# Block attention: masked scores two steps ahead, in a third buffer, with the value products between the score steps

### What is the reference?

```python
def masked_softmax(s, mask):
    s = jnp.where(mask, s.astype(jnp.float32), -1e30)
    return jnp.where(mask, jax.nn.softmax(s, axis=-1), 0.0)
...
        p_s = masked_softmax(jnp.einsum('bgrqd,bgqmd->bgrqm', qb, k_sel), mask_s[:, :, None])
        o_s = jnp.einsum('bgrqm,bgqmd->bgrqd', p_s.astype(v_sel.dtype), v_sel)
...
        p_w = masked_softmax(jnp.einsum('bgrqd,bgkd->bgrqk', qb, k_win), mask_w)
        o_w = jnp.einsum('bgrqk,bgkd->bgrqd', p_w.astype(v_win.dtype), v_win)
        return jnp.stack([o_c, o_s, o_w], axis=-1)
...
    return jnp.einsum('bthdk,bthk->bthd', out, gates).reshape(B, T, H * dh)
```

### What does the change do?

`nprob` gets a third buffer, in space that the compression rows held earlier in the mixer. The masked scores of a unit go to buffer w % 3. Unit 0 scores and masks six steps (0 to 5), and unit w after it the steps 4w+2 to 4w+5: the last two of its own and the first two of unit w+1. On TensorE the first two of these stand ahead of `pair_pv(w - 2)`, the other two behind it and ahead of `pair_turn(w - 1)`. On VectorE all four stand behind `pair_scale(w - 1)`. ScalarE's order is unchanged. The wait that protects the buffer is for the transposes of the unit three earlier instead of two earlier.

```diff
-        nprob = [[view(W0 + 2560 * i + 1280 * e, 1280) for e in range(2)] for i in range(2)]
+        nprob = [[view((W0, W0 + 2560, 2048)[i] + 1280 * e, 1280) for e in range(2)] for i in range(3)]
...
+        def steps_of(w):
+
+            return range(NT * w + 2 if w else 0, min(NT * w + 6, 8 * NT))
...
-                def pair_scores(w):
-
-                    j, win = pair(w)
-                    keys = (m2["ks"], m2["kw"])[win]
-                    for t in range(NT):
-                        step = NT * w + t
+                def pair_scores(steps):
+
+                    for step in steps:
+                        w, t = step // NT, step % NT
+                        j, win = pair(w)
+                        keys = (m2["ks"], m2["kw"])[win]
                         if step >= 2:
                             pe.wait_ge(*ns_m(l, step - 1))
...
                 for w in range(10):
-                    if w < 8:
-                        pair_scores(w)
+                    pair_scores(steps_of(w)[:-2])
...
                     if w >= 2:
                         pair_pv(w - 2)
+                    pair_scores(steps_of(w)[-2:])
                     if 1 <= w < 9:
                         pair_turn(w - 1)
...
-                    if w < 8:
-                        for t in range(NT):
-                            ve.wait_ge(*ns_s(l, NT * w + t + 1))
-                            if w >= 2 and t == 0:
-                                ve.wait_ge(*ns_t(l, 8 * (w - 1)))
...
+                    for step in steps_of(w):
+                        ws, t = step // NT, step % NT
+                        ve.wait_ge(*ns_s(l, step + 1))
+                        if ws >= 3 and t == 0:
+                            ve.wait_ge(*ns_t(l, 8 * (ws - 2)))
```

More of the change, by code:

```diff
@@ L1192, in pair_turn @@
                                 last = pe.transpose(bank[6 + e][:, (t - st) * P:(t - st + 1) * P],
-                                                    nprob[w % 2][e][:, off:off + P], C("ident"))
+                                                    nprob[w % 3][e][:, off:off + P], C("ident"))
                             last.then_inc(ns_t.sem, 1)
@@ L1752, in mixer2 @@
                                 c = 8 * (w % 2) + 4 * e + t
-                                p_ = nprob[w % 2][e][:, PS0[t]:PS0[t] + (t + 1) * P]
+                                p_ = nprob[w % 3][e][:, PS0[t]:PS0[t] + (t + 1) * P]
                                 last = sc.activation(p_, p_, ACT.Exp, bias=small[:, c:c + 1], scale=-1.0,
@@ L2337, in pair_scale @@
                         for t in range(NT):
-                            v = nprob[w % 2][e][:, PS0[t]:PS0[t] + (t + 1) * P]
+                            v = nprob[w % 3][e][:, PS0[t]:PS0[t] + (t + 1) * P]
                             last = ve.tensor_scalar(v, v, small[:, 32 + c + 4 * e + t:33 + c + 4 * e + t], None, ALU.mult)
@@ L2345, in mixer2 @@
                         pair_scale(w - 1)
-                    if w < 8:
-                        for t in range(NT):
-                            ve.wait_ge(*ns_s(l, NT * w + t + 1))
-                            if w >= 2 and t == 0:
-                                ve.wait_ge(*ns_t(l, 8 * (w - 1)))
[L2351 to L2359, removed]
+                    for step in steps_of(w):
[3 more added lines that the diff above has]
+                            ve.wait_ge(*ns_t(l, 8 * (ws - 2)))
+                        ve.memset(small[:, 60 + t:61 + t], 0.0)
+                        for e in range(2):
+                            c = 8 * (ws % 2) + 4 * e + t
+                            n = (t + 1) * P
+                            last = ve.tensor_tensor_reduce(
+                                nprob[ws % 3][e][:, PS0[t]:PS0[t] + n], pair_bank(step, e)[:, 0:n],
+                                mask[:, 4 * P - n:4 * P], op0=ALU.add, op1=ALU.min, scale=-1.0, scalar=3e38,
+                                accum_out=small[:, c:c + 1])
+                        last.then_inc(ns_m.sem, 1)
                 for hd in range(8):
```

### What does the profiler show before the change?

The page is one execution under the profiler, slowest core; times in us unless marked ns, Lnnn a source line. Parts: engine busy times, 40 slices in busy tenths (PEclk is TensorE's granted clock), DMA queues, the critical chain, the costliest instruction groups (busy, mean ns, idle before and its releaser), DMA issues.

```text
span 3360.3 us, 43425 instructions
## 1 busy us (share of the span) xinstructions
PE 3239.6 (96%) x15264; PEld 2498.3 (74%) x15264; DVE 1411.2 (42%) x2550; ACT 737.6 (22%) x1512; POOL 1803.1 (54%) x833
## 2 busy tenths in 40 slices
PE   7899999989999999998999999999999899999997
PEld 6688888868888878874566888877787466688886
DVE  3655430355441233875323445123387532344411
ACT  4310100331100232436301110023243630110001
POOL 4267778427777775000245777777500034577774
PEclk9999999999999999999999999999999999999998
DMA  3122222203222222110122222222211012222221
GB/s 117 45 90 94 94 94 100 70 26 109 94 94 94 90 86 76 45 64 13 51 75 94 96 94 94 94 89 88 76 45 64 13 51 83 86 102 94 94 94 63
DMA packets 71576, 262.96 MB, mean 78 GB/s; under 512 B 8064, under 2 KB 8064, under 8 KB 71296
## 3 DMA queue, kind: packets, MB, share of 16 engines
q1 hardware_dynamic: 71280, 259.53, 22.5%
q10 hardware_dynamic: 144, 1.45, 0.1%
HBM read 258.85 MB, written 2.10 MB: 78 GB/s over the span
## 4 chain that ended last, share of the span: by engine, by line
PE 63%; POOL 15%; issue 14%; DVE 5%; ACT 2%; POOLq 0%; DMA 0%; DVEq 0%; SPq 0%; ACTq 0%
PE bank L590 61%; POOL w_hi L1305 9%; POOL w_lo L1311 6%; PE bank L1192 1%; ACT arena L1765 1%; DVE arena L2355 1%; DVE rope L1808 1%; DVE arena L1811 0%; ACT arena L1754 0%; DVE arena L1808 0%; DVE arena L2167 0%; DVE rope L1811 0%; DVE w_lo L2193 0%; ACT arena L1438 0%; DVE h_lo L1835 0%
## 5 line engine op out<-in xcount | busy, mean ns | idle before, releaser
L1305 POOL TENSOR_TENSOR w_hi<-ring,one 128x1024 fp32r<-128x1024 f32 x406 | 771.8, 1901 | 1471.6 <-DMA ring<-wstream 828.6
L1311 POOL TENSOR_TENSOR w_lo<-ring,w_hi 128x1024 fp32r<-128x1024 f32 x398 | 986.7, 2479 | 31.3
L590 PE MATMUL bank<-h_hi,w_hi 128*128 128x512 f32 x2256 | 912.4, 404 | 4.2 <-DVE h_lo L1835 2.1
L590 PE MATMUL bank<-h_hi,w_lo 128*128 128x512 f32 x2256 | 892.7, 396 | 0.0
L590 PE MATMUL bank<-h_lo,w_hi 128*128 128x512 f32 x2256 | 891.7, 395 | 0.0
L590 PEld LDWEIGHTS bank<-h_hi,w_hi 128*128 128x128 f32 x2256 | 423.2, 188 | 108.0 <-issue 3.9
L590 PEld LDWEIGHTS bank<-h_hi,w_lo 128*128 128x128 f32 x2256 | 425.4, 189 | 105.0
L590 PE MATMUL bank<-act_hi,w_hi 128*128 128x512 f32 (+1 forms) x1296 | 483.6, 404 | 18.2 <-DVE act_lo L2045 9.2
L590 PEld LDWEIGHTS bank<-h_lo,w_hi 128*128 128x128 f32 x2256 | 424.5, 188 | 100.5 <-issue 2.4
L590 PE MATMUL bank<-act_hi,w_lo 128*128 (+1 forms) x1056 | 421.7, 399 | 0.0
L590 PE MATMUL bank<-act_lo,w_hi 128*128 (+1 forms) x816 | 321.9, 395 | 0.0
(11 more groups left out here) (236 smaller groups left out, 2935.6 us busy)
## 6 DMA issues: line engine op xcount, KB each, us to landing
ring<-wstream SPq DMA_DIRECT2D x480, 512.0 KB, 3.5
par<-params SPq DMA_DIRECT2D x5, 656.5 KB, 5.9
x<-xT SPq DMA_DIRECT2D x4, 512.0 KB, 7.9
outT<-h SPq DMA_DIRECT2D x4, 512.0 KB, 2.7
cst<-const ACTq DMA_DIRECT2D x1, 1412.0 KB, 9.2
arena<-pos SPq DMA_DIRECT2D x1, 256.0 KB, 2.6
cst<-const SPq DMA_DIRECT2D x1, 24.5 KB, 2.3
```

The lines of the kernel that those rows point to most:

```text
L590: return pe.matmul(out, lhsT, rhs, start=start, stop=stop)
L1305: return po.tensor_tensor(out, a, one.broadcast_to([P, n]), ALU.mult)
L1311: po.tensor_tensor(pair_[1], raw, pair_[0].bitcast(F32), ALU.subtract).then_inc(done.sem, 1)
```

### How fast was the old version?

| | |
|---|---|
| time, median of 3 runs | 3369.41 us (3369.2 to 3371.22) |
| the profiled execution's own time | 3362.36 us |
| its span | 3360.3 us |
| mean granted TensorE clock | 0.980 |
| PE busy | 3239.6 us (96%) |
| VectorE busy | 1411.2 us (42%) |
| ScalarE busy | 737.6 us (22%) |
| GpSimd busy | 1803.1 us (54%) |

### Did it help?

Change in run time: -0.16%.

The changed kernel takes 3365.87 us (median of 22 runs, 3360.09 to 3375.55); the kernel before takes 3370.39 us over the same number of runs (3363.18 to 3378.78). The ratio is 0.9984, 95% interval 0.9977 to 0.9992. The change is faster by about 5 us, where 19 us were forecast.

A forecast was written before the change was run, and what follows sets the result against it. The prediction saw a loop through all three engines, ScalarE busiest; 7 us from six steady units plus 2 to 3 us from the first two made about 9.5 us a layer, 19 us in two: 3350 us, between 3340 and 3361.

The forecast's parts named there:

- six steady units: Attention loop: each unit falls from 10.06 and 10.13 us to 8.7 to 9.1, 1.2 us less, 7 us over six.
- the first two units: Start of a layer's attention, 26.35 us: masking two steps of unit 1 during unit 0's exponentials saves 2 to 3 us.
- an outcome within 0.2%: Whole kernel: time within 0.2% of the kernel before, chance 0.14, beside faster 0.81 and slower 0.05.
- The idle time that the forecast wanted removed: ScalarE's 0.86 us wait for the first mask before each unit's first exponential goes, plus some 0.3 us at later steps.
- TensorE's next transposes would come no later: Steady unit: TensorE's work before the transposes stays, but no score waits for a mask there; no delay against the exponentials' end.
- The busy time of ScalarE: Steady unit: ScalarE taken as busiest in true work, 8.08 and 8.52 us of 10.06 and 10.13.
- the rest moves up with the attention: After the attention: gates and merge wait for its end and move up with it; no separate size given.
- The way to slower that was named: Steady unit: transposes behind two scores waiting for masks, themselves behind scaling; half a microsecond more a unit, 3377 us; slower 0.05.

### Why was the prediction wrong?

The forecast was 19 us, about 9.5 us in each of two layers: 7 us from six steady units of 1.2 us less each (a unit is one branch of one pair of heads, with four score steps; a layer has units 0 to 7), and 2 to 3 us from the first two units, the head. The kernel became faster by about 5 us, or 0.16%; an outcome within 0.2% had been given a chance of 0.14. In the traces a layer's attention is 2.0 us shorter instead of 9.5: the units up to the transposes of unit 6 gave 3.4 us and not 7, the head gave 4.0, and 5.4 us were lost behind the transposes of unit 6.

**The main cause: the last unit was taken for a unit like the others.** The forecast counted six steady units that gain alike, and did not write out what the order becomes when only two steps are left. In unit 7 the list of steps is 30 and 31 alone. The slice that puts the last two steps behind the value products then takes both, so nothing stands ahead. TensorE does 3 us of value products of unit 5 first, the mask of step 30 comes late, and ScalarE waits 3.23 us for it. From the transposes of unit 6 to those of unit 7 the first layer takes 11.76 us where it took 6.44 before. With these two steps alone moved ahead of the value products, that stretch is 6.44 us again, so as the sixth steady unit it had nothing to give: in the kernel before, too, TensorE has no score step left in it. The kernel then takes 3355.8 us, ratio 0.9964 to the kernel before (0.9950 to 0.9978), against 0.9984 with the change as made. The Trainium skill, page "PSUM — Partial Sum Buffer", section "Engine vs sequencer instructions", says that matrix products start and complete in program order. The trace agrees: the transposes of unit 5 ended before 1606, and the mask that step 30 waits for before 1603, yet TensorE starts on the scores of step 30 only at 1609.13, behind the value products, and VectorE starts the mask of step 30 at 1610.11, after 4.55 us of idle time.

**The delay costs twice, through the clock.** Because ScalarE is late, TensorE stands idle for 3.02 us in the transposes of unit 6. About a microsecond after it resumes, its granted clock falls from 1.00 to 0.50, and the value products of unit 6 take 4.54 us where they took 2.37 before. With the two steps left late and 2.74 us of filler products put into the gap, the clock stayed at 1.00, these value products took 2.38 us, and the stretch fell from 11.76 to 9.19 us. So of the 5.3 us lost there, 2.6 are clock and the rest is the late mask. The Trainium skill, page "TensorE: Matmul & The Clock Gate", section "What's actually happening", says that a gate sets TensorE's clock by how busy the engine has been. The trace agrees, with 1.00 up to the idle stretch and 0.50 from about a microsecond behind it.

**The gain of a steady unit was sized at 1.2 us and is 0.53 us.** The idle time that the forecast wanted removed did go: the first exponential of a unit follows the copies at once, where it waited 0.86 us for its mask before. The step that failed is that TensorE's next transposes would come no later against the end of the exponentials. ScalarE now waits 0.76 us for the first transposes instead. TensorE's run of score steps and value products between two lots of transposes takes 4.94 us in even units and 5.94 us in odd ones without a wait for a mask, and sets the unit together with the transposes and copies. With the last two steps moved ahead, leaving 0.65 us of value products out of every unit made each unit 0.64 to 0.65 us shorter, so that engine is the limit. The busy time of ScalarE, 8.1 to 8.5 us of a 10.1 us unit, was the wrong lower bound: the transposes and copies alternate, and TensorE can't use the time of the copies for its other products, which stand behind the transposes in its order. The busy time of TensorE in the profile before spoke against 1.2 us: 9.12 and 9.23 us of units of 10.06 and 10.13, so by the profile's count only some 0.9 us of idle time, and the change takes no work off it. The one wait of TensorE for a mask, 0.34 us in a unit, went; its waits for copies between the transposes, 0.25 and 0.16 us, stayed. The last full unit, with two score steps less left on TensorE, gained 1.32 us, so the stretches from unit 1 to unit 6 gave 3.4 us a layer and not 7.

**The first two units were sized too low.** 2 to 3 us were forecast; 4.0 and 3.9 us came. The granted clock there rose from 0.74 to 0.85 at the same time, and how much of the gain is the clock's isn't shown: with the same order of work the head took 21.37 us in one execution, at 0.92, and 23.72 us in another, at 0.78.

**That the rest moves up with the attention** fits: the two attentions are 4.0 us shorter in all, and the medians differ by 4.5 us. The way to slower that was named, transposes behind scores that wait for masks, wasn't met in the steady units, where TensorE has no wait for a mask. With all four score steps ahead of the value products, waits for masks do stand ahead of the transposes: 0.29 and 0.74 us of waits, units of 10.87 us, and a ratio of 0.9997 (0.9983 to 1.0012). So putting value products between the score steps is what makes running ahead pay in this kernel.

### What carries over to other kernels?

When work is moved ahead in a pipeline, write out the order of each engine's queue for the first and the last iterations too: an index that is right for full units can put the last piece behind the longest work. Look for the engine whose in-order queue becomes gapless after the change; its run, not the busy time of the engine that was waiting before, is the new bound. Hold a forecast against the busy time of every engine: 8.7 to 9.1 us a unit were forecast where TensorE alone was busy for 9.12 and 9.23. And look at the granted clock behind a new idle stretch on TensorE: here 3.02 us of it put the work behind it at half clock, which cost 2.6 us more.

### What was not expected of the hardware?

An addition of work made the kernel's attention shorter: three useless products (2.74 us) took 2.57 us off the stretch they were put in, by keeping the granted clock at 1.00.

After the 3.02 us gap the low clock came only about a microsecond after TensorE had resumed, and lasted more than 6 us, from about 1616 to past 1622, though TensorE was busy nearly all the time from 1618 on.

Executions of one kernel differ by more than the whole gain, and their time goes with TensorE's mean granted clock. Of 22 executions of the kernel before, measured beside the experiments, the four fastest (3359.96 to 3361.72 us) had 0.981 or 0.982, the four slowest (3374.07 to 3378.12 us) 0.976 to 0.978. The stretch from the end of the first layer's attention to the first mask of the second's, which no edit touches, took 1002.3 us in the profile before, 1003.8 in that after and 1007.6 in the one with the last two steps ahead. The time of TensorE (second number) grew by nearly as much, for the same number of matmuls but one:

```profile
1622.51:2624.78 1002.27, 983.67 (x4577) 764.00 (x4576) 412.86 (x711) 194.45 (x359) 533.77 (x244) 0.99 0.24 81
1626.89:2630.71 1003.82, 985.10 (x4577) 765.14 (x4576) 413.62 (x710) 194.51 (x359) 535.09 (x244) 0.99 0.25 81
1617.69:2625.33 1007.64, 989.25 (x4576) 768.44 (x4576) 413.69 (x710) 194.53 (x359) 535.01 (x244) 0.99 0.25 81
```

What lowers the clock more in one execution than in another isn't shown here.
